# Six of twelve RMS norms: column sums by fp32 products with a full matrix of ones, root and reciprocal over all 512 columns

## The edit

In norms 5 to 10 the last chunk's square is no longer added to `sumsq`. Two fp32 products of the full 128x128 matrix of ones, with `sumsq` (chunks 0 to 6) and with the last square, each of 512 columns, put the sum into every partition of one PSUM bank. ScalarE takes the root of it in two halves of 256 columns (with 1/1024 as scale), into `sumsq`, and VectorE the reciprocal of each half in place; the normed chunks read it from SBUF after both halves. The diagonal matrices and the products that spread them are gone in these norms, and the fillers after the sum become one group of 12 in place of 6 and 10. The other six norms stay as they are; their semaphore counts are renumbered.

```diff
+        WIDE = (5, 6, 7, 8, 9, 10)
+        NARROW = {q: n for n, q in enumerate(q for q in range(12) if q not in WIDE)}
...
             def norm_tail(q, hname, shift):
                 nc.scalar.activation(scratch1[:], small[:, 65:66], ACT.Sqrt)
-                act.wait_ge(s_mean, q + 1)
-                nc.scalar.activation(sd4[:, 0, :], bank[7][:, 0:NB], ACT.Sqrt, bias=small[:, 65:66]).then_inc(s_sd, 1)
+                if q in WIDE:
+                    act.wait_ge(s_sum, 7 * q + 7)
+                    for n in range(2):
+                        half = slice(256 * n, 256 * n + 256)
+                        nc.scalar.activation(sumsq[:, half], bank[7][:, half], ACT.Sqrt, bias=small[:, 65:66], scale=1.0 / D)\
+                            .then_inc(s_wsd, 1)
+                else:
+                    deviation(q)
...
             def add_square(q, k):
-                if k == 0:
+                if k == 0 or (k == 7 and q in WIDE):
                     return
...
             def norm_tail(q, hname, gains, shift=None):
-                rstd_diagonals(q)
+                if q in WIDE:
+                    for n in range(2):
+                        half, w = slice(256 * n, 256 * n + 256), 2 * WIDE.index(q) + n + 1
+                        dve.wait_ge(s_wsd, w)
+                        V.reciprocal(sumsq[:, half], sumsq[:, half]).then_inc(s_wrstd, 1)
+                    dve.wait_ge(s_wrstd, w)
+                    rstd = sumsq
+                else:
+                    rstd_diagonals(q)
+                    rstd = bank[6]
                 if q in LATE:
                     split_lo(N0[LATE[q]] + 1)
-                dve.wait_ge(s_spread, q + 1)
-                rstd = bank[6]
+                if q not in WIDE:
+                    dve.wait_ge(s_spread, NARROW[q] + 1)
...
             def mean(q):
...
                     keep_warm(9)
+                if q in WIDE:
+
+                    pe.wait_ge(s_sum, 7 * q + 6)
+                    T.matmul(bank[7][:], ones_r[:].bitcast(F32), sumsq[:], start=True, stop=False)
+                    pe.wait_ge(s_sq, 8 * q + 8)
+                    T.matmul(bank[7][:], ones_r[:].bitcast(F32), sq[:, (7 * q + 6) % 2, :], start=False, stop=True).then_inc(s_sum, 1)
+                    keep_warm(12)
+                    return
                 square_sums(q)
```

More of the change, by code:

```diff
@@ L331, in program @@
         s_wide = sem("rstd_in_sbuf")
+        s_wsd = sem("deviation_on_all_partitions")
+        s_wrstd = sem("rstd_on_all_partitions_in_sbuf")
         s_even = sem("even_chunk_of_a_slab_done")
@@ L560, in square_chunk @@
                 if k == 0:
-                    if q:
-                        act.wait_ge(s_sd, q)
+                    if q and q - 1 not in WIDE:
+                        act.wait_ge(s_sd, NARROW[q - 1] + 1)
                     nc.scalar.activation(sumsq[:], xT[:, 0, :], ACT.Square).then_inc(s_sq, 1)
@@ L575, in deviation @@
             def deviation(q):
-                act.wait_ge(s_mean, q + 1)
+                act.wait_ge(s_mean, NARROW[q] + 1)
                 nc.scalar.activation(sd4[:, 0, :], bank[7][:, 0:NB], ACT.Sqrt, bias=small[:, 65:66]).then_inc(s_sd, 1)
@@ L921, in rstd_diagonals @@
                 eye = ident.unsqueeze(1).to_broadcast([P, NB, P])
-                dve.wait_ge(s_sd, q + 1)
+                dve.wait_ge(s_sd, NARROW[q] + 1)
                 link(V.reciprocal(inv, sd4[:, 0, :]))
@@ L926, in rstd_diagonals @@
                 V.tensor_tensor(diag_hi[:], eye, hi.unsqueeze(2).to_broadcast([P, NB, P]), ALU.mult).then_inc(s_rstd, 1)
-                dve.wait_ge(s_rstd, 2 * q + 1)
+                dve.wait_ge(s_rstd, 2 * NARROW[q] + 1)
                 V.tensor_tensor(diag_lo[:], eye, lo.unsqueeze(2).to_broadcast([P, NB, P]), ALU.mult).then_inc(s_rstd, 1)
@@ L992, in body @@
                         rstd_diagonals(2 * f + 1)
-                        dve.wait_ge(s_spread, 2 * f + 2)
+                        dve.wait_ge(s_spread, NARROW[2 * f + 1] + 1)
                         V.tensor_copy(rstd_all[:], bank[6][:]).then_inc(s_wide, 1)
@@ L1601, in spread @@
                 for n, d in enumerate((diag_hi, diag_lo)):
-                    pe.wait_ge(s_rstd, 2 * q + n + 1)
+                    pe.wait_ge(s_rstd, 2 * NARROW[q] + n + 1)
                     ins = T.matmul(bank[6][:], ones_r[:], d[:].rearrange("p b t -> p (b t)"), start=n == 0, stop=n == 1)
```

## The program it belongs to

```python
def rms_norm(x, g):
    xf = x.astype(jnp.float32)
    y = xf * lax.rsqrt(jnp.mean(xf * xf, axis=-1, keepdims=True) + RMS_EPS)
    return (y * g.astype(jnp.float32)).astype(x.dtype)

def modulate(h, shift, scale):
    return h * (1 + scale[:, None, :]) + shift[:, None, :]
...
    for l in range(2):
        mod = c_act @ ada_w[l] + ada_b[l]
        sh1, sc1, g1, sh2, sc2, g2, sh3, sc3, g3 = jnp.split(mod, N_MOD, axis=-1)
        h = modulate(rms_norm(x, norm_ffn1[l]), sh1, sc1)
        x = x + 0.5 * g1[:, None, :] * swiglu_2(h, ffn1_w_in[l], ffn1_w_out[l])
        h = modulate(rms_norm(x, norm_mix[l]), sh2, sc2)
        x = x + g2[:, None, :] * token_mix(h, cos, sin, mix_w_in[l], sgu_w[l], sgu_b[l], mix_w_out[l])
        h = modulate(rms_norm(x, norm_ffn2[l]), sh3, sc3)
        x = x + 0.5 * g3[:, None, :] * swiglu_2(h, ffn2_w_in[l], ffn2_w_out[l])
```

## The kernel as it stood

| | |
|---|---|
| time, median of 3 runs | 3347.87 us (3347.31 to 3353.97) |
| the profiled execution | 3347.61 us, span 3345.9 us |
| granted TensorE clock, share of full speed | 0.968 |
| TensorE busy | 3198.9 us (96%) |
| VectorE busy | 1818.4 us (54%) |
| ScalarE busy | 1203.2 us (36%) |
| chain that ended last: TensorE, VectorE, ScalarE, issue | 85%, 10%, 2%, 2% |
| products of slabs with `h_hi`, 512 columns (L1561) | 2864, mean 397 ns |
| square of a chunk on ScalarE, 128x512 (L567) | 84, mean 627 ns |
| addition to `sumsq` on VectorE, 128x512 (L915) | 84, mean 686 ns |
| root of 128x4 on ScalarE (L582) | 9, mean 262 ns |

### One profiled run, no edit

How to read it: one execution, slowest core, us unless ns; L and a number is a source line. 1 busy time by engine, 2 the same in 40 slices (tenths; PEclk the granted TensorE clock), 3 DMA queues, 4 the chain that set the end, 5 groups by cost and what they waited for, 6 DMA issues and landing times.

```text
span 3345.9 us, 39221 instructions
## 1 busy us (share of the span) xinstructions
PE 3198.9 (96%) x14135; PEld 2580.3 (77%) x14135; DVE 1818.4 (54%) x2880; ACT 1203.2 (36%) x1709; POOL 138.5 (4%) x120
## 2 busy tenths in 40 slices
PE   7999999998999999999997999999999998899998
PEld 5788888766888878888775788887888776678887
DVE  6677526555776256643684676424332577553324
ACT  3323223364333233432333444324432333443422
POOL 0000000000000000000030000000000022000000
PEclk8999999999999999999997999999999998899999
DMA  3356323201554226633320265332332321023321
GB/s 112 120 182 195 95 94 106 89 1 57 166 188 154 94 63 198 197 98 94 80 82 20 76 201 194 98 94 83 99 94 94 93 75 57 26 82 94 100 94 63
DMA packets 262762, 351.60 MB, mean 105 GB/s; under 512 B 16392, under 2 KB 208136, under 8 KB 262664
## 3 DMA queue, kind: packets, MB, share of 16 engines
q1 hardware_dynamic: 240768, 270.57, 26.2%
q0 software_dynamic: 21216, 79.30, 7.3%
q10 hardware_dynamic: 680, 0.43, 0.0%
HBM read 349.87 MB, written 2.10 MB: 105 GB/s over the span
## 4 chain that ended last, share of the span: by engine, by line
PE 85%; DVE 10%; ACT 2%; issue 2%; DMA 0%; SPq 0%; DVEq 0%; ACTq 0%
PE bank L1561 28%; PE bank L1563 27%; PE bank L1562 27%; DVE a_score L1265 1%; DVE a_m L1259 1%; PE bank L1953 1%; DVE sumsq L915 1%; DVE w_lo L906 1%; PE bank L1870 1%; ACT w_hi L555 1%; DVE rot L1169 0%; DVE turned L1168 0%; PE bank L1597 0%; ACT probs L803 0%; DVE xT L965 0%
## 5 line engine op out<-in xcount | busy, mean ns | idle before, releaser
L906 DVE TENSOR_TENSOR w_lo<-raw,w_hi 128x1024 fp32r<-128x1024 f32 x478 | 585.0, 1225 | 1206.0 <-ACT w_hi L555 1202.9
L1561 PE MATMUL bank<-h_hi,w_hi 128*128 128x512 f32 x2864 | 1137.5, 397 | 13.6 <-DVE h_lo L960 5.5
L1562 PE MATMUL bank<-h_lo,w_hi 128*128 128x512 f32 x2864 | 1123.8, 392 | 0.0
L1563 PE MATMUL bank<-h_hi,w_lo 128*128 128x512 f32 x2864 | 1123.7, 392 | 0.0
L555 ACT ACTIVATE w_hi<-raw 128x1024 fp32r<-128x1024 f32 x508 | 538.4, 1060 | 1391.6 <-PE bank L1563 1387.3
L1561 PEld LDWEIGHTS bank<-h_hi,w_hi 128*128 128x128 f32 x2864 | 543.1, 190 | 141.3 <-issue 26.8
L1563 PEld LDWEIGHTS bank<-h_hi,w_lo 128*128 128x128 f32 x2864 | 543.1, 190 | 115.7
L1562 PEld LDWEIGHTS bank<-h_lo,w_hi 128*128 128x128 f32 x2864 | 543.9, 190 | 109.5
L1563 PE MATMUL bank<-act_hi,w_lo 128*128 (+1 forms) x1120 | 442.4, 395 | 0.0
L1561 PE MATMUL bank<-act_hi,w_hi 128*128 (+1 forms) x1120 | 442.4, 395 | 0.0
L1562 PE MATMUL bank<-act_lo,w_hi 128*128 (+1 forms) x1120 | 442.3, 395 | 0.0
(11 more groups left out here) (253 smaller groups left out, 2534.4 us busy)
## 6 DMA issues: line engine op xcount, KB each, us to landing
raw<-in_ffn_w_in_dram SPq DMA_DIRECT2D x176, 512.0 KB, 3.6
ada_w<-in_ada_w_dram POOLq DMA_DIRECT2D x72, 1024.0 KB, 5.6
raw<-in_ffn_w_out_dram SPq DMA_DIRECT2D x88, 512.0 KB, 3.6
raw<-in_ffn_w_gate_dram SPq DMA_DIRECT2D x44, 512.0 KB, 3.9
raw<-in_ffn_w_up_dram SPq DMA_DIRECT2D x44, 512.0 KB, 3.9
raw<-in_ffn_w_down_dram SPq DMA_DIRECT2D x44, 512.0 KB, 3.7
raw<-in_mix_w_in_dram SPq DMA_DIRECT2D x44, 512.0 KB, 3.7
raw<-in_attn_w_qkv_dram SPq DMA_DIRECT2D x24, 512.0 KB, 3.6
```

Of the source, the lines that this page charges most:

```text
L906: V.tensor_tensor(w_lo[:, nb % SPL, :], raw[:, nb % RAW, :], w_hi[:, nb % SPL, :].bitcast(F32), ALU.subtract).then_inc(s_lo, 1)
L1561: T.matmul(dst, wh, mh, start=first, stop=False)
L1562: T.matmul(dst, wh, ml, start=False, stop=False)
L1563: return T.matmul(dst, wl, mh, start=False, stop=last)
```

## Timing with the edit

Slower: a run takes 0.59% more time than it did.

| | before | after |
|---|---|---|
| time, median | 3347.87 us (3338.66 to 3353.97, 5 runs) | 3365.82 us (3363.75 to 3370.33, 5 runs) |
| ratio to before | | 1.0059, interval 1.0039 to 1.0079 |
| span of the profiled execution | 3345.9 us | 3362.0 us |
| granted TensorE clock | 0.968 | 0.969 |

The kernel became slower by 0.6%, 18.0 us by the medians and 16.1 us by the profiled spans. The kernel before scatters: 23 later runs took 3337.99 to 3353.02 us, 11 of them at most 3340.3 us and 11 at least 3347.28 us, with the median 3343.59 us; against that median the change costs 22.2 us.

A forecast was written before the change was run, and what follows sets the result against it. TensorE, busy for 96% of the span, was taken to wait around each norm on a serial chain. Six norms times 3.5 us (2 us chain, 1.5 us low clock) gave 21 us more: 3369 us, range 3357 to 3380.

The forecast's parts named there:

- The chain to the end of the second reciprocal: In each changed norm, from the last square's end: 6.1 us with 0.2 us of hand-overs, 2 us longer than before.
- both fp32 products together: The two 512-column fp32 products that sum the squares: about four passes, 0.9 us each at full clock, 1.8 us for both.
- half a root: ScalarE's root of 256 columns in the chain: near 0.45 us, between 0.26 us for four columns and 0.63 us for a 512-column square.
- both reciprocals: VectorE's two 256-column reciprocals, awaited by the normed chunks: 6.5 ns a column, 1.8 us each, 3.6 us for both.
- Six norms times 2 us: The chain's share of the loss: each of the six changed norms gets a chain 2 us longer.
- The low clock lasts longer behind the gap: Fillers end some 6 us ahead of the slabs' products, so the low clock lasts longer after that, worth 1.5 us a norm.
- The strongest way to the other side: Wide reciprocals cost 0.8 us instead of 3.6, chains get 0.8 us shorter, fillers end closer to the work: 3343 us.
- Nothing else moves: Outside the six norms the forecast had no term: its whole loss was six norms times 3.5 us, 21 us.

## Afterwards

### Why the prediction was right

Forecast were 3369 us, 12 us for a longer chain and 9 us for a low clock behind it. Measured were 3365.82 us, 18.0 us above before (ratio 1.0059, 1.0039 to 1.0079). **The main cause is that each wide norm puts two reciprocals of 256 columns, 1.72 us each, one behind the other on the path to the next slabs' products; with these reciprocals alone replaced by an operation of 0.29 us the kernel took 3343.47 us, 0.9997 of before (0.9985 to 1.0008).** In the traces that gave back 15.2 of the 19.9 us lost between the last square and the 60th slab product of the six norms; the other 4.7 us were still lost, and token mixers 9.6 us shorter than before hid them. The second cause is that the filler products now end 6.1 us ahead of the slabs' products, which then run for longer at the low clock; with more fillers and nothing else changed the kernel took 3359.35 us. The 19.9 us split into 9.4 us up to the first slab product and 10.5 us behind it.

Point by point:

- *The chain to the end of the second reciprocal takes 6.1 us, 2 us more than the 4.08 us that the chain to the second diagonal matrix took.* This is the path from the end of the last square. In the norm q = 7 it measured 5.88 us, 1.8 us more. The terms: both fp32 products together 1.98 us from the first's start to the last's end (forecast 1.8), half a root 0.47 us (0.45), both reciprocals 3.36 us (3.6). What carried it was a series of short operations: reciprocals of 4, 32 and 64 columns at 178, 344 and 553 ns. Fixed cost and slope can be read from such a series. The forecast took the slope of the last pair, 6.5 ns a column (that of the first pair is 5.9 ns), hence 1.80 us for 256 columns; measured were 1.72 us, or 6.1 ns for each column from 64 to 256. The Trainium skill, "VectorE: DVE Perf Modes", section "Walkthrough: the 8-slice pipeline in each mode", says that a reciprocal is a hardware iterative divide with a repeat count of 8. The trace agrees in kind: 1.72 us for 256 columns, where a multiply-add of 256 columns takes 0.29 us.
- *Six norms times 2 us, 12 us.* Measured 9.4 us, the term that was mis-sized. Up to the first slab product five norms became 1.5 to 1.9 us longer each, but the norm q = 5 only 0.14 us. Before, its four-column sum ran at the low clock and took 1.86 us instead of 1.05 us. And it has no slab's low part to split ahead of the chunks: in the other norms the spreading products ran beside that split and cost nothing, but in this one they were on the path (VectorE waited 0.89 us for them ahead of the first chunk), and the change took them off it. I had taken one norm for all six.
- *The low clock lasts longer behind the gap, 1.5 us a norm, 9 us.* Measured 10.5 us: the first 60 slab products took 94.7 instead of 84.2 us over the six norms. With 58 fillers in place of 12 (48 in the norm q = 5), the granted clock was 1.00 and they took 84.0 us. The size was about right, the reason wasn't. In the norm q = 7 the granted clock was 0.50 from 1907.2 to 1914.0 us before, with the slabs' products starting at 1912.75 us, so that 1.2 us of it fell on them; in the kernel after it was 0.50 from 1914.6 to 1921.4 us, with the products starting at 1916.05 us, so that 5.3 us fell on them. The low stretch came later and was no longer covered by fillers; it didn't last longer. Nor does a longer gap cost more: in the kernel before without its ten fillers TensorE idled 2.63 us, and the products lost 9.7 us all the same. That the size came close is luck in part: the forecast gave no row from which its 1.5 us a norm was worked out.
- *The strongest way to the other side: a wide reciprocal is cheap, and the kernel ends at 3343 us.* The reciprocal wasn't cheap. The kernel in which it was cheap measured 3343.47 us, but the agreement is partly luck: its chains were 3.4 us shorter than those of before in all (2.6 us of that in the norm q = 5), the low clock stayed in five of six norms (8.2 us lost), and the two token mixers of its profiled execution were 4.0 and 5.7 us shorter than those of before, for a reason that stays open.
- *Nothing else moves, as the sum implies.* From the norm q = 5 on, the stages between the norms kept their lengths within 0.7 us, but for the two token mixers, whose lengths lay between 271.3 and 279.3 us in five profiled kernels. Between before and after they hid 3.7 us of the loss. Whether their length belongs to the kernel or to the single execution, one trace of each kernel doesn't show.

The two terms err in opposite directions, 2.6 us too much and 1.5 us too little, so the total of 21 us is closer to the 19.9 us that the traces show in these six norms than its parts are to theirs. That is luck too.

### What to carry to other kernels

Broadcasting a sum by a full matrix of ones saves the way back onto all partitions, but it turns every later step from a few columns into the full width; price each such step by its slope per column, and a reciprocal first of all (178 ns for 4 columns and 1724 ns for 256 here, where a multiply-add of 256 took 295 ns). When a chain gets longer, the filler products that cover it have to be laid out anew, so that they reach up to the first product: here the regrouping cost as much as the chain did. Where a clock loss is suspected, count the time of a fixed number of products behind the gap rather than the idle time ahead of it.

### What the runs showed of the hardware beyond that

The length of the gap ahead of the products doesn't tell what the clock costs behind it. In norm 7 a gap of 2.63 us (before without its ten fillers) was followed by a granted clock of 0.77 over the next 12 us, and a gap of 6.10 us (after) by 0.78; but in norm 5 of the kernel without reciprocals a gap of 2.26 us was followed by 1.00. In the gap of 6.10 us the clock was still full for the first 4.5 us, in which TensorE did nothing. Over the six norms these 12 us had 0.92 to 1.00 before, 0.76 to 0.85 after, 0.75 to 0.86 in before without its ten fillers, and 1.00 in all six with 58 fillers (48 in norm 5). Products of 512 columns that follow each other stand in the records with 0.63 us at 1.2 GHz (granted clock 0.50) and 0.39 us at 2.4 GHz (1.00).

The spread of the kernel before, 3338 to 3353 us over 23 later runs, has a likely source in the same clock: its 11 shortest runs have a mean granted clock of 0.972 or 0.973, its 11 longest 0.965 to 0.968. In the first token mixer there is a stretch in which VectorE selects the largest scores and TensorE is busy for less than half the time. The 20 us behind it, of before and then of after, show a granted clock of 0.68 and of 0.93, and the mixers took 277.05 and 271.37 us:

```profile
1768.14:1788.14 20.00, 20.00 (x64) 13.65 (x63) 5.15 (x18) 7.09 (x21) 0.00 (x0) 0.68 0.00 1
```

```profile
1775.19:1795.19 20.00, 20.00 (x90) 14.29 (x90) 6.45 (x20) 7.93 (x23) 0.00 (x0) 0.93 0.07 22
```

The kernel without reciprocals had 0.93 there and 273.09 us, the one with 58 fillers 0.65 and 278.19 us. Over the ten mixers of the five traces the order is the same: the three of 271.3 to 271.7 us had a granted clock of 0.94 over their whole length, those of 273.1 and 277.1 us had 0.93 and 0.92, and the five of 277.3 to 279.3 us had 0.91. That the clock decides is thus read from traces; no run tried it, and what sets it in one execution or another is open.
